# ScalarE copies both halves of the turned attention weights; the first key tile's sums are issued behind the third key tile

## What was changed

Two things. The sums of the first key tile's squares ("ks", 0) are issued behind the projection of the third key tile ("k", 2) and no longer ahead of it; since banks are given in the order of this list, the two also exchange banks. And the copies of the turned weights' second half (part 1) go from VectorE to ScalarE, which copies parts 0, 1 (and 2 for the unit of small rows) one after the other, ahead of that step's sigmoids.

```diff
-FIRST_JOBS = [..., ("v", TOK - 1), ("r", 1), ("i", 1), ("ks", 0), ("k", 2),
+FIRST_JOBS = [..., ("v", TOK - 1), ("r", 1), ("i", 1), ("k", 2), ("ks", 0),
               ("k", 3), ("ks", 1), ("q", 0), ...
@@ ScalarE
                 if step >= 2:
                     banks.wait_filled(act, ("O", GROUP_OF[step - 2]))
-                for part, a, n in ((0, 0, 512), (2, 1024, P)) if u == HEADS else ((0, 0, 512),):
+                for part, a, n in ((0, 0, 512), (1, 512, 512), (2, 1024, P))[0:3 if u == HEADS else 2]:
                     key = ("T", u, part)
                     banks.wait_filled(act, key)
                     banks.take(act.activation(wt[:, step % 2, a:a + n], banks.out(key)[:, 0:n], ACT.Copy), key)
@@ VectorE
-            def turned(step):
-                u = UNIT_ORDER[step]
-                key = ("T", u, 1)
-                banks.wait_filled(dve, key)
-                if step >= 2:
-                    banks.wait_filled(dve, ("O", GROUP_OF[step - 2]))
-                banks.take(dve.tensor_copy(wt[:, step % 2, 512:1024], banks.out(key)), key)
...
             for step in range(FIRST_LOGITS, UNITS + 2):
-                turned(step - 2)
                 if step == SMALL_TURN:
                     small_output()
```

More of the change, by code:

```diff
@@ L231, in whole_block @@
         return self.whole[:, (n - SLAB_OUT0) % WHOLE, k * P:(k + 1) * P]
-FIRST_JOBS = [("x", 2), ("r", 0), ("i", 0), ("x", 3), ("k", 0), ("k", 1), ("v", TOK - 1), ("r", 1), ("i", 1), ("ks", 0), ("k", 2),
+FIRST_JOBS = [("x", 2), ("r", 0), ("i", 0), ("x", 3), ("k", 0), ("k", 1), ("v", TOK - 1), ("r", 1), ("i", 1), ("k", 2), ("ks", 0),
               ("k", 3), ("ks", 1), ("q", 0), ("q", 1), ("q", 2), ("r", 2), ("i", 2), ("q", 3), ("g", 0), ("g", 1),
```

## The computation

```python
proj = xn @ w_in
q, k, v, xb, gb = jnp.split(proj, [W_A, 2 * W_A, 3 * W_A, 3 * W_A + W_B], axis=-1)
q = rmsnorm(q.reshape(b, t, H_A, HD_A), gq)      # 8 heads x 64
k = rmsnorm(k.reshape(b, t, H_A, HD_A), gk)
...
z = einsum('bqhd,bkhd->bhqk', q, k) * HD_A ** -0.5 + bias
log_keep = where(causal, log_sigmoid(-z), 0.0)
log_after = cumsum(log_keep, axis=3, reverse=True) - log_keep
w = where(causal, exp(log_sigmoid(z) + log_after), 0.0)
out = einsum('bhqk,bkhd->bqhd', w, v)
```

## The kernel as it stood

| | us |
|---|---|
| median of 3 runs | 579.84 |
| the profiled execution, its time | 579.86 |
| its span on the slowest core (core 2) | 578.1 |
| spans of the eight cores | 573.6 to 578.1 |
| PE busy / DVE busy / ACT busy | 549.3 / 244.6 / 219.7 |

### Profiler output for the unedited kernel

How to read it: one execution, slowest core, us unless ns; L and a number is a source line. 1 busy time by engine, 2 the same in 40 slices (tenths; PEclk the granted TensorE clock), 3 DMA queues, 4 the chain that set the end, 5 groups by cost and what they waited for, 6 DMA issues and landing times.

```text
span 578.1 us, 10609 instructions; the slowest of 8 cores (573.6 to 578.1 us)
## 1 busy us (share of the span) xinstructions
PE 549.3 (95%) x4348; PEld 518.5 (90%) x4349; DVE 244.6 (42%) x552; ACT 219.7 (38%) x377; POOL 80.1 (14%) x152
## 2 busy tenths in 40 slices
PE   2989998998999877999999999999999999999998
PEld 2989996997787646899999999999999999999998
DVE  2989564956343678223333330012632333333000
ACT  3954529589585654242222211113424222221000
POOL 0040222223121000021111110000002111111000
PEclk9999999999799998999999999999999999999999
DMA  8943012150646997399888988988768899888860
GB/s 200 320 133 110 1 37 73 37 177 6 255 183 213 240 291 270 118 310 327 279 278 279 284 280 276 285 277 270 252 198 274 293 299 327 284 270 287 284 174 16
DMA packets 37968, 126.72 MB, mean 219 GB/s; under 512 B 4640, under 2 KB 7968, under 8 KB 37408
## 3 DMA queue, kind: packets, MB, share of 16 engines
q1 hardware_dynamic: 37632, 121.85, 65.7%
q0 software_dynamic: 288, 4.19, 2.0%
HBM read 119.00 MB, written 7.02 MB: 218 GB/s over the span
## 4 chain that ended last, share of the span: by engine, by line
PE 82%; DVE 5%; issue 3%; SPq 3%; ACT 2%; DMA 2%; POOL 1%; ACTq 0%; DVEq 0%; POOLq 0%
PE psum L746 58%; PE psum L560 11%; PE psum L599 7%; DMA slab_raw<-slabs 2%; DVE keep L1438 2%; SPq L458 1%; PE psum L723 1%; PE psum L693 1%; SPq L467 1%; PE psum L644 1%; PE psum L681 1%; PE psum L614 1%; SPq L465 1%; PE psum L625 1%; ACT lru_i L874 0%
## 5 line engine op out<-in xcount | busy, mean ns | idle before, releaser
L746 PE MATMUL psum<-xn_a,slab_whole 128*128 128x138 f32 (+1 forms) x1536 | 181.8, 281 | 0.0
L746 PEld LDWEIGHTS psum<-xn_a,slab_whole 128*128 128x128 f32 x1536 | 181.4, 190 | 0.0
L746 PE MATMUL psum<-hidden,slab_whole 128*128 128x138 f32 x768 | 90.6, 281 | 0.0
L746 PEld LDWEIGHTS psum<-hidden,slab_whole 128*128 128x128 f32 x768 | 90.4, 190 | 0.0
L560 PE MATMUL psum<-xn_window_split,slab_hi 128*128 128x344 f32 (+1 forms) x288 | 69.4, 321 | 0.7 <-DVE xb_padded L1248 0.7
L1060 ACT ACTIVATE gate_conv<-gate_padded,params 128x142 f32<-128x142 f32 x48 | 24.2, 505 | 95.6 <-DVE gate_padded L1515 95.6
L1502 DVE TENSOR_TENSOR x_residual<-x_residual,psum 128x138 f32<-128x138 f32 (+1 forms) x32 | 9.6, 299 | 106.4 <-PE psum L746 106.4
L1512 DVE TENSOR_TENSOR gate_padded<-psum,rms_scale_own 128x132 f32<-128x132 f32 (+1 forms) x48 | 14.2, 295 | 92.4 <-PE psum L746 87.2
L560 PEld LDWEIGHTS psum<-xn_window_split,slab_hi 128*128 128x128 f32 x288 | 50.3, 189 | 1.5 <-DVE xb_padded L1248 0.9
L560 PE MATMUL psum<-xn_window_split,slab_lo 128*128 128x344 f32 (+1 forms) x144 | 46.4, 322 | 0.0
L599 PE MATMUL psum<-slab_hi,xn_window_split 128*128 128x512 f32 x128 | 43.0, 412 | 0.0
(11 more groups left out here) (189 smaller groups left out, 683.1 us busy)
## 6 DMA issues: line engine op xcount, KB each, us to landing
slab_whole<-slabs SPq DMA_DIRECT2D x176, 512.0 KB, 5.1
slab_raw<-slabs SPq DMA_DIRECT2D x20, 512.0 KB, 4.6
x_window<-x SPq DMA_DIRECT2D x8, 517.0 KB, 12.2
k_pages_of_sequence<-slab_raw SPq DMA_DIRECT2D x1, 2048.0 KB, 6.3
v_pages_of_sequence<-slab_raw SPq DMA_DIRECT2D x1, 2048.0 KB, 7.5
k_pages<-k_pages_of_sequence SPq DMA_DIRECT2D x1, 2048.0 KB, 13.8
v_pages<-v_pages_of_sequence SPq DMA_DIRECT2D x1, 2048.0 KB, 22.2
out_cv<-v_tokens_odd SPq DMA_DIRECT2D x2, 512.0 KB, 7.7
```

The costliest lines, as they stand in the source:

```text
L746: mm = pe.matmul(out[:, first:T], w.whole_block(n + r, k), src[:, r * KT + k, first:T], start=start and r == 0 and i == 0, stop=stop and last)
```

## A guess before measuring

VectorE's list was taken to pace the attention, TensorE the dense layers behind. Gains of 2.2 + 2.5 + 1.6 = 6.3 us, plus 0 to 0.2 from the key sums, gave 573.8 us, 8 times in 10 between 570.8 and 577.5.

## Timing with the edit

The edit saved 1.0% of the run time.

| | before | after |
|---|---|---|
| median, us (10 runs each) | 579.84 | 573.75 |
| ratio, 95% interval | | 0.9895 (0.9878 to 0.9912) |
| the profiled execution, its time / its span | 579.86 / 578.1 | 575.71 / 573.9 |
| spans of the eight cores | 573.6 to 578.1 | 569.0 to 573.9 |

The change made the kernel 6.1 us faster. The experiments ran in two later sessions, on chips that granted a clock of about 0.81 for some 160 us of the dense layers (on nearly all cores in the first session, on some in the second); their times, of the kernel before too, lie some 25 us higher, so each is compared only with the kernel before on the same chip.

The account below looks back on a forecast made before the run.

Parts of the forecast that it names:

- the main mechanism: In the attention, VectorE's list of scan, product and copy sets the pace; nine copies of some 0.6 us go to ScalarE.
- On ScalarE the copies follow the turn directly, worth 2.5 us: Small rows' weights: second half no longer copied behind VectorE's next scan and product, where TensorE stood 3.21 us; about 2.5 us.
- 1.6 us of the clock come back: Behind TensorE's wait at the small rows' value products: clock low over about 3.2 us; without the wait about 1.6 us return.
- The turn of the small rows' weights comes 2.2 us earlier: In the attention: scans start earlier step by step, half the copies' time lost to waits; turn at 221.57 us about 2.2 earlier.
- The key sums' move gains 0 to 0.2 us, as VectorE and ScalarE are busy without a gap: At the key sums: a 1.5 us bank wait goes but mostly returns as longer wait for GpSimd; 0 to 0.2 us gained.
- The way that was named for a slower kernel: ScalarE's added copies delay sigmoids some 0.5 us in each of nine steps, longer key-sums wait lengthens low clock; about 585 us.

## Afterwards

### Why the prediction was right, and which step of it failed

The prediction was 573.8 us, between 570.8 and 577.5; measured 573.75. The direction, the size and the main mechanism were right; one step was wrong, and one gain was given back in part without having been foreseen. That the number was met within 0.1 us is luck: the single executions scatter over 4 us, the key sums brought more than was forecast, and the copies brought less in the profiled execution.

**The main cause** of the outcome is that a copy stood in the wrong engine's list. Before, VectorE copied the second half of the small rows' weights only behind the next unit's scan and product, 3.5 us behind the start of their turn on TensorE, and TensorE stood 3.21 us. With that one copy of 0.69 us on ScalarE, and nothing else changed, the attention was 3.6 us shorter and the kernel 3.7 us faster (ratio 0.9928, 0.9903 to 0.9952), more than half of the whole gain. The other eight copies brought 2.1 us more of the attention.

**"On ScalarE the copies follow the turn directly, worth 2.5 us."** Right in kind, a little large: from the turn to the value products it was 4.41 us and is 2.37, 2.0 us less. The term missed that ScalarE does the copies one after another: the three take 1.25 us, and TensorE still waits 1.17.

**"1.6 us of the clock come back."** Right. Eight value products took 0.65 us for 3.2 us behind the wait and 0.41 from then on, the lower and the higher level of the granted clock (0.50 from 226 to 228 us on core 2, 1.00 from 230 us on). Without the long wait they take 0.43 from the first on, and from there to the dense layers it is 9.53 us in place of 11.09 (mean over the cores), 1.6 less. The mean hides a spread: before, this stretch took from 9.51 us on a core whose clock did not fall to 12.32 us.

**"The turn of the small rows' weights comes 2.2 us earlier."** Right only where the cached keys' pages have landed. Its size was an estimate, half of the copies' time, and took a copy on VectorE for 0.6 us where the trace has 0.69. With the copies alone moved, on the six cores whose clock was not low there, the stretch from the first turn up to that turn was 2.1 us shorter (26.90 us in place of 28.97); in the profiled execution of the whole change it was not shorter at all (29.00). There the pages landed 14.9 to 17.1 us behind their issue, and on seven cores the logits that need them waited 1.0 to 2.8 us and started 0.1 us behind the landing (on core 2 at 207.0 us); on the eighth core a short fall of the clock took the time instead. The prediction had read the waits of before, in which this transfer does not appear, since TensorE came too late to notice it: on core 2 the pages landed at 208.8 us and the logits started at 211.1, and on core 4 less than 0.3 us lay between them. With the pages' load issued ahead of three stores no core waited for it. The step should have asked what the next arrival is once the engine comes 2 us earlier.

**"The key sums' move gains 0 to 0.2 us, as VectorE and ScalarE are busy without a gap."** This step failed. Moved alone, the sums brought 1.1 us (605.38 against 606.48, two runs against six), and the last key sums started 1.3 us earlier on every core. Part of VectorE's time without a gap was no work: a cast of eight columns showed as 1.24 us, because GpSimd was in its part of a slab split and the cast ended with it, 0.02 us behind; with GpSimd idle it takes 0.16 to 0.17. That split waits, through ScalarE's part of it, for the end of a key tile on TensorE, so the earlier key tiles took away both the block and the wait for the scales that ScalarE computes from these tiles. The block alone is worth nothing: with the cast moved out of GpSimd's way but the key tiles where they were, the cast took 0.16 us and the norm behind it started 32.5 us behind the second recurrence gates, as before. The scales alone could bring at most 0.15 us, the time that VectorE stood ahead of that norm before. The trace agrees with the Trainium skill, "SBUF — State Buffer", section "Who interferes with whom", which says that casts can enter a mode that uses the port pair shared with GpSimd, and that whoever issues first holds it for its whole instruction while the other fully blocks: the cast, begun 0.56 us into GpSimd's split, ended 0.02 us behind it.

**The sum.** Forecast 6.3 us from the copies and 0 to 0.2 from the sums. In the attention the copies saved 2.1 + 2.0 + 1.6 = 5.7 us where the pages were on time. Measured alone, the copies brought 6.7 us (5.3 to 7.8) and the sums 1.1, together 7.8; measured together, 6.1 in the first measurement and 6.4 in a second one on another chip. The copies' interval can hold the whole difference, so it is not shown that anything is missing. In the first measurement the pages' landing takes some time. A further candidate is TensorE's wait ahead of the last key sums, which the move lengthens from 2.8 to 3.3 us at most: a stretch of low clock around it (33.3 us and more from those sums to the first logits, in place of 32.05) appears on 33 of 40 cores with the sums moved and on 19 of 32 without, two of these at 0.81 throughout. That is a count over few executions and no test.

The way that was named for a slower kernel did not come as a loss: ScalarE's sigmoids do hold up scans now. On core 2 VectorE waits for them 3.12, 0.80, 4.81 and 0.47 us ahead of four scans where it waited for none before (the 4.81 holds the late small rows' logits), in place of 7.6 us ahead of its own copies; yet the third scan starts 0.6 us and the last 0.9 us earlier behind the first than they did. TensorE waits 4.4 us for ScalarE's copies ahead of the heads' value products (L710), where it waited 3.1 us for both engines; in exchange it lost 2.8 us of waits for VectorE's products. The pace of the attention is now set by ScalarE as much as by VectorE.

### What to carry to other kernels

Where an engine runs one list in order, price an operation by what stands ahead of it in the list when its input is ready, and not by its own time: one copy of 0.69 us cost 3.6 us. Before counting a gain in full, look in the trace for what lands shortly before the work that will come earlier, on every core (here pages 2.3 us ahead of it on core 2 and less than 0.3 on core 4), as it becomes the next wait. And do not take a busy engine for a working one: here an operation that was seven times as long as elsewhere, and ended with one on another engine, was a wait, and it disappeared when the other moved.

### What the runs showed of the hardware

The cast may not be the only instruction that GpSimd holds up. In the kernel with the work on the page numbers moved earlier, core 2, the first key tile's norm starts within a slab split of GpSimd in the same way:

```profile
108.97 1.73 POOL L199 TENSOR_TENSOR slab_lo<-slab_raw,slab_hi 128x512 fp32r<-128x512 f32 x1
109.48 2.32 DVE L1322 SCALAR_TENSOR_TENSOR k_columns<-k_columns,params,head_scale 128x1034 f32<-128x1034 f32 x1
...
111.72 0.16 DVE L1301 CAST page_rows_float<-page_numbers 128x8 f32<-128x8 int32 x1
```

It takes 2.32 us, while the second tile's norm, which starts with GpSimd idle, takes 1.30. The first tile's norm takes 2.31 to 2.33 us on every core of every kernel here; that the split is the cause, and that its 1.0 us would shorten the kernel, was not tried.

The 2 MB load of the key pages, issued 2.4 to 2.5 us behind the first turn of the attention, took from 11.9 to 17.1 us to land on the cores of the seven kernels that issue it there (13.5 to 17.1 in the two executions of the whole change), and 10.5 to 13.0 us when it was issued ahead of the three stores. Why the same load lands later in one execution than in another was not found.
